# Every second half chunk of layer 1's modulation summed on GpSimd instead of TensorE

## The diff under test

Of the 16 half chunks, the even ones stay on TensorE, now in every third step from step 4 on, and all from slot 0. The odd ones are loaded into slot 1; GpSimd multiplies the 8 blocks of 256 columns by `cond` in place and adds them in three halving steps, into one of two parts of `rstd`. TensorE turns these sums into columns in steps 8, 11, 15, 18, 22, 25, 29 and 32. Slot 1 is loaded again when the fourth of GpSimd's steps on it is done. The high parts of the first two output weight tiles are made in steps 28 and 34 instead of 28 and 30.

```diff
--- before.py
+++ after.py
@@ -42,7 +42,8 @@
 LATE = 2 * D // T
 HALVES = 4 * D // HALF
 VALUE_STEPS = KD // 2
-HALF_AT = [VALUE_STEPS + m for m in range(3 * HALVES // 2) if m % 3 < 2]
+ROWS_AT = [VALUE_STEPS + 3 * m for m in range(HALVES // 2)]
+SUMMED_AT = [2 * VALUE_STEPS + 7 * m // 2 for m in range(HALVES // 2)]
 OUT_AHEAD = 4
 C_Q, C_KV, C_QI, C_KI = 0, HEADS * HD, HEADS * HD + RANK, HEADS * HD + RANK + IH * ID
 C_WI = C_KI + ID
@@ -438,6 +439,11 @@
 
         late_bank = (3, 4, 5, 2)
 
+        def half_sum(n):
+
+            q = n // 2 % 2 * HALF
+            return rstd[:, q:q + HALF]
+
         def out_raw(m):
 
             if 2 <= m < 2 + OUT_AHEAD:
@@ -720,21 +726,26 @@
                         mm.then_inc(psum_full[b], 1)
 
                 def half_rows(n):
-                    pe.wait_ge(sem(f"half_loaded{n % 2}"), 16 * (n // 2 + 2))
+                    pe.wait_ge(sem("half_loaded0"), 16 * (n // 2 + 2))
                     take(7)
                     for k in range(KD):
                         r = 32 * (k % 4)
-                        mm = nc.tensor.matmul(bank[7][r:r + 32, 0:HALF], cond[:, k, :], half_ring[:, n % 2, k, :],
+                        mm = nc.tensor.matmul(bank[7][r:r + 32, 0:HALF], cond[:, k, :], half_ring[:, 0, k, :],
                                               start=(k < 4), stop=(k >= KD - 4))
                     mm.then_inc(psum_full[7], 1)
 
                 def half_columns(n):
-                    pe.wait_ge(psum_free[7], base[7] + VALUE_STEPS + n + 1)
+                    if n % 2:
+                        pe.wait_ge(sem("half_summed"), 4 * (n // 2) + 4)
+                    else:
+                        pe.wait_ge(psum_free[7], base[7] + VALUE_STEPS + n // 2 + 1)
+                    part = half_sum(n) if n % 2 else half_part
                     for c in range(2):
                         col = HALF + 2 * D // P + 2 * n + c
-                        mm = nc.tensor.matmul(bank[7][:, col:col + 1], half_part[:, c * P:(c + 1) * P], ones[:, 0:1],
+                        mm = nc.tensor.matmul(bank[7][:, col:col + 1], part[:, c * P:(c + 1) * P], ones[:, 0:1],
                                               start=True, stop=True)
-                    return mm
+                    if n % 2:
+                        mm.then_inc(sem("halves_turned"), 1)
 
                 def outputs(hp):
                     b = 6
@@ -777,12 +788,12 @@
                     if m < VALUE_STEPS:
                         values_tile(2 * m)
                         values_tile(2 * m + 1)
-                    if m - 1 in HALF_AT:
-                        mm = half_columns(HALF_AT.index(m - 1))
-                        if m - 1 == HALF_AT[-1]:
-                            mm.then_inc(sem("halves_turned"), 1)
-                    if m in HALF_AT:
-                        half_rows(HALF_AT.index(m))
+                    if m - 1 in ROWS_AT:
+                        half_columns(2 * ROWS_AT.index(m - 1))
+                    if m in SUMMED_AT:
+                        half_columns(2 * SUMMED_AT.index(m) + 1)
+                    if m in ROWS_AT:
+                        half_rows(2 * ROWS_AT.index(m))
 
                 out_tile(0, KD - 2, KD)
                 for m in range(1, KD):
@@ -1180,8 +1191,10 @@
                              ).then_inc(sem(f"half_loaded{s}" if n in (2, 3) else f"ada_loaded{s}"), 16)
 
             def load_half(n):
-                if n >= 2:
-                    sp.wait_ge(psum_full[7], marks["heads"][7] + VALUE_STEPS + n - 1)
+                if n >= 2 and n % 2:
+                    sp.wait_ge(sem("half_summed"), 4 * (n // 2))
+                elif n >= 2:
+                    sp.wait_ge(psum_full[7], marks["heads"][7] + VALUE_STEPS + n // 2)
                 sp.dma_start(half_ring[:, n % 2, :, :],
                              ada_w[1, :, 2 * D + n * HALF:2 * D + (n + 1) * HALF].rearrange("(k p) c -> p k c", p=P)
                              ).then_inc(sem(f"half_loaded{n % 2}"), 16)
@@ -1616,6 +1629,22 @@
             in_low(13)
             ada_sums(9)
             in_low(14)
+            def half_sums(n):
+
+                pool.wait_ge(sem("half_loaded1"), 16 * (n // 2 + 2))
+                part = half_ring[:, 1, :, :]
+                nc.gpsimd.tensor_tensor(part, part, cond[:, :, 0:1].to_broadcast([P, KD, HALF]), ALU.mult
+                                        ).then_inc(sem("half_summed"), 1)
+                for step, width in enumerate((4, 2, 1)):
+                    pool.wait_ge(sem("half_summed"), 4 * (n // 2) + step + 1)
+                    if width == 1 and n > 3:
+                        pool.wait_ge(sem("halves_turned"), n // 2 - 1)
+                    to = part[:, 0:width, :] if width > 1 else half_sum(n).unsqueeze(1)
+                    nc.gpsimd.tensor_tensor(to, part[:, 0:width, :], part[:, width:2 * width, :], ALU.add
+                                            ).then_inc(sem("half_summed"), 1)
+
+            for n in range(1, HALVES, 2):
+                half_sums(n)
             for s in range(2):
                 pool.wait_ge(sem(f"high_done{s}"), marks["attn_out"][f"split{s}"] + 1)
                 nc.gpsimd.tensor_tensor(aw[:, s, 1, :, :], w_ring[:, s, :, :], aw[:, s, 0, :, :].bitcast(F32), ALU.subtract
@@ -1974,10 +2003,13 @@
                         nc.scalar.activation(o_hi[:, hp, :], bank[6][:, :], ACT.Copy).then_inc(sem("ao_high"), 1)
                     for j in (2 * m, 2 * m + 1) if m < VALUE_STEPS else ():
                         evac(6 + j % 2, vA[:, j // 2, (j % 2) * T:(j % 2 + 1) * T])
-                    if m in HALF_AT:
+                    if m in ROWS_AT:
                         evac(7, half_part[:, :], bank[7][:, 0:HALF])
-                    if m in (HALF_AT[-1] + 2, HALF_AT[-1] + 4):
-                        out_high((m - HALF_AT[-1]) // 2 - 1)
+                    if m == ROWS_AT[-1] + 3:
+                        out_high(0)
+                    if m == PAIR_STEPS + LAG - 1:
+                        act.wait_ge(sem("half_summed"), 4 * (HALVES // 2))
+                        out_high(1)
                 for m in range(2, KD):
                     out_high(m)
 
@@ -2538,7 +2570,7 @@
                     if m >= TT + LAG + 1 and (m - LAG - 1) % TT == 0:
                         output_low((m - LAG - 1) // TT - 1)
                 output_low(KD - 1)
-                dve.wait_ge(sem("halves_turned"), 1)
+                dve.wait_ge(sem("halves_turned"), HALVES // 2)
                 nc.vector.tensor_copy(mods[:, 1, 0:G_M], adab[:, 1, 0:G_M])
                 nc.vector.tensor_tensor(mods[:, 1, G_M:], bank[7][:, HALF + G_M:HALF + 6 * KD], adab[:, 1, G_M:], ALU.add
                                         ).then_inc(sem("mods_ready"), 1)
```

## What the kernel has to compute

```python
cond = jax.nn.silu(c)
for layer in range(DEPTH):
    mod = cond @ ada_w[layer] + ada_b[layer]
    sh_m, sc_m, g_m, sh_f, sc_f, g_f = jnp.split(mod, 6, axis=-1)
    h = modulate(rms_norm(x), sh_m, sc_m)
    ...
    x = x + g_m[:, None, :] * mix
    h = modulate(rms_norm(x), sh_f, sc_f)
    x = x + g_f[:, None, :] * peer_ffn(...)
```

## The kernel as it stood

| | |
|---|---|
| time, median of 3 | 3538.48 us (3535.4 to 3541.85) |
| span of the profiled execution | 3545.4 us |
| TensorE busy (matmul) | 3445.5 us, 97% |
| VectorE busy | 2618.3 us, 74% |
| ScalarE busy | 1782.3 us, 50% |
| GpSimd busy | 1146.3 us, 32% |
| TensorE busy from 200 to 260 us (head loop) | 60.0 of 60 us |
| GpSimd busy from 200 to 260 us | 0.0 us |
| TensorE busy from 265 to 280 us (end of the loop) | 11.3 of 15 us |

### Profiler output for the unedited kernel

The page is one execution under the profiler, slowest core; times in us unless marked ns, Lnnn a source line. Parts: engine busy times, 40 slices in busy tenths (PEclk is TensorE's granted clock), DMA queues, the critical chain, the costliest instruction groups (busy, mean ns, idle before and its releaser), DMA issues.

```text
span 3545.4 us, 62942 instructions
## 1 busy us (share of the span) xinstructions
PE 3445.5 (97%) x20002; PEld 3168.1 (89%) x20002; DVE 2618.3 (74%) x4805; ACT 1782.3 (50%) x3234; POOL 1146.3 (32%) x866
## 2 busy tenths in 40 slices
PE   7998999999999999998999999999999999999998
PEld 5656899999999999997776787799999999999998
DVE  5864768579987888886888443567569996888886
ACT  3474355567773333336884233445557775333333
POOL 0302342534441222223663002443434442222222
PEclk9999999999999999999999999999999999999999
DMA  8463355889999999992557642345699999999995
GB/s 301 139 207 120 100 164 172 283 307 361 371 381 371 347 346 343 352 346 74 171 174 204 163 134 78 88 127 172 213 342 317 374 378 367 358 339 339 339 341 209
DMA packets 519872, 914.10 MB, mean 258 GB/s; under 512 B 70352, under 2 KB 359248, under 8 KB 511312
## 3 DMA queue, kind: packets, MB, share of 16 engines
q1 hardware_dynamic: 446032, 644.23, 53.1%
q0 software_dynamic: 73728, 268.47, 21.2%
HBM read 782.54 MB, written 130.02 MB: 257 GB/s over the span
## 4 chain that ended last, share of the span: by engine, by line
PE 84%; ACT 5%; DVE 4%; DMA 3%; issue 2%; SPq 1%; POOL 0%; DVEq 0%; ACTq 0%
PE bank L835 10%; PE bank L833 10%; PE bank L834 10%; PE bank L905 10%; PE bank L906 10%; PE bank L907 10%; PE bank L881 5%; PE bank L1060 2%; PE bank L498 2%; PE bank L1069 1%; DMA w_ring<-b_w_in 1%; DVE oh L2738 1%; PE bank L617 1%; PE bank L844 1%; PE bank L1134 1%
## 5 line engine op out<-in xcount | busy, mean ns | idle before, releaser
L833 PE MATMUL bank<-hx,hl 128*128 128x384 f32 (+1 forms) x2304 | 797.9, 346 | 0.8 <-POOL hl L1649 0.8
L835 PE MATMUL bank<-hx,hl 128*128 128x384 f32 (+1 forms) x2304 | 786.0, 341 | 0.0
L834 PE MATMUL bank<-hx,hl 128*128 128x384 f32 (+1 forms) x2304 | 785.5, 341 | 0.0
L905 PE MATMUL bank<-W,hl 128*128 128x384 f32 x2016 | 681.2, 338 | 6.3 <-DVE W L2776 6.3
L907 PE MATMUL bank<-W,hl 128*128 128x384 f32 x2016 | 680.8, 338 | 0.0
L906 PE MATMUL bank<-W,hl 128*128 128x384 f32 x2016 | 680.7, 338 | 0.0
L1672 POOL DMA_INDIRECT rows<-p_v,erow x256 | 262.0, 1024 | 860.7 <-DVE xtok L2783 838.7
L1672 POOL DMA_INDIRECT rows<-p_u,erow x256 | 358.1, 1399 | 405.9 <-DVE rows L2709 368.0
L1996 ACT ACTIVATE hl<-hT 128x1024 fp32r<-128x1024 f32 x272 | 287.7, 1058 | 364.8 <-PE bank L907 318.8
L1996 ACT ACTIVATE hl<-w_ring 128x1024 fp32r<-128x1024 f32 x272 | 287.5, 1058 | 347.5 <-PE bank L907 313.5
L833 PEld LDWEIGHTS bank<-hx,hl 128*128 128x128 f32 x2304 | 434.2, 188 | 11.1 <-POOL hl L1649 1.0
(11 more groups left out here) (386 smaller groups left out, 5540.1 us busy)
## 6 DMA issues: line engine op xcount, KB each, us to landing
w_ring<-p_u_t SPq DMA_DIRECT2D x128, 512.0 KB, 5.4
hT<-p_u_t SPq DMA_DIRECT2D x128, 512.0 KB, 6.1
w_ring<-p_v SPq DMA_DIRECT2D x128, 512.0 KB, 6.3
hT<-p_v SPq DMA_DIRECT2D x128, 512.0 KB, 6.8
act_scratch<-hT SPq DMA_DIRECT2D x256, 192.0 KB, 4.3
g_scratch<-gst SPq DMA_DIRECT2D x48, 1024.0 KB, 6.9
gg<-g_scratch SPq DMA_DIRECT2D x64, 768.0 KB, 7.3
ua<-act_scratch SPq DMA_DIRECT2D x256, 192.0 KB, 5.6
```

The source lines that it names most:

```text
L833: nc.tensor.matmul(bank[s][:, c:], hi, hx[:, 0, k, c:], start=(k == 0), stop=False)
L834: nc.tensor.matmul(bank[s][:, c:], hi, hx[:, 1, k, c:], start=False, stop=False)
L835: mm = nc.tensor.matmul(bank[s][:, c:], lo, hx[:, 0, k, c:], start=False, stop=(k == KD - 1))
L905: nc.tensor.matmul(bank[j][:, P:], hi, W[:, s, 0, :], start=first, stop=False)
```

## Expected

TensorE was taken to bound the head loop up to about 265 us; the slot's rounds would start the last slice at 313 instead of 288.75, so 3,538.5 + 24, about 3,563 us, range 3,550 to 3,577.

## On the chip

The edit cost 0.81% of the run time.

The changed kernel takes 3,566.73 us (median of 6, 3,560.15 to 3,577.47), the kernel before 3,538.43 us (median of 6, 3,532.45 to 3,546.39) on the same chip. The ratio is 1.0081, with a 95% interval from 1.006 to 1.0103: slower by 28 us. The span of the profiled execution went from 3,545.4 to 3,569.7 us.

The account below looks back on a forecast made before the run.

Parts of the forecast that it names:

- The direction, the size and the place: Slower, chance 0.88: the head loop's last slice starts 24 us later, and the output projection and everything after move by that.
- The terms of the chain: Odd halves in slot 1: 5.4 us for a load to land plus 9.0 us of GpSimd passes, 14.4 us a round.
- Four passes: GpSimd's product and three sums per odd half: 4.7, 2.35, 1.28 and 0.65 us, 9.0 us per half, 72 us in all.
- The second sum: Its load waits behind the first even reload until 197.1, lands in 7.9 us, sums in 9.0; done at 214.5.
- A round: Load and four passes on slot 1 repeat every 14.4 us, while TensorE asks for a sum every some 10 us.
- the last sum: GpSimd's sum of the last odd half: six further rounds of 14.4 us after 214.5 end at 301.
- The step that failed: TensorE waits in order for the last sum at step 32 of 35; the last slice starts at 313, not 288.75.
- The two terms of that way: After the last sum: 2.35 us for the output weights' low half, 9.6 us from first output product to last slice.
- The rival: GpSimd's passes and loads fit within 10 us per half, no wait arises, 8 us come off: 3,530 us; chance faster 0.06.
- The gain of 8 us: In TensorE's head loop, 8 of 16 row passes of 1.00 us each are taken out; the column turns stay.

## Looking back

### Why the prediction was right, and what it left out

The main cause: the sums that went to GpSimd slow the head loop in two ways, and in the timed runs either of them alone costs about as much as the whole change, 28 us. One is a chain: all odd half chunks go through one slot of the ring, where load and sum take turns, 13.7 us a round, and the loads of the even ones, for which TensorE waits, stand behind in SyncE's queue. The other is a hold: VectorE's plain scalings from SBUF to SBUF (of `nmx` and `prob`) do not proceed while a pass on GpSimd runs; one over two elements took 2.38 us instead of 0.17.

With the whole computation kept, a second slot alone, which leaves the hold, left the kernel at 1.0078 times the time before (1.0053 to 1.0103). One slot with the scalings issued in a form that also sums its output, which is not held, leaves the chain and left it at 1.0081 (1.0059 to 1.0103). Both together brought it to 0.9993 (0.9976 to 1.001), and that form in the kernel before made no difference (0.9999). In the profiled loops, from the rows of step 4 to the last slice of the first output tile, the hold alone cost 22.2 us, the chain alone 19.4, and the change 27.2.

- **The direction, the size and the place were right.** 3,563 us was forecast for a reason that the runs bear out: the odd halves share one slot, load and sum take turns, the loop is longer, and the output projection starts later. In the profiled execution the last slice of the first output tile starts 25.7 us later by the clock of the trace (24 were forecast).
- **The terms of the chain were near.** Four passes were put at 9.0 us and took 8.3 (204.06 to 212.39): the product over 2,048 elements took 3.62 us where 4.7 was estimated from additions of two full tiles; the sums took 2.35, 1.33 and 0.80. The second sum was put at 214.5 us (the terms given for it, 197.1 + 7.9 + 9.0, make 214.0) and ended at 212.4. A round was put at 14.4 us and took 13.7, so the last sum ended at 294.4 us, not at 301.
- **The step that failed: that TensorE waits for the last sum at step 32, and the rest follows at its old pace.** The trace shows no wait of TensorE for a sum. It waited for the even halves' loads, which SyncE issues behind the odd ones and which had no part in the forecast: the rows of step 25 came at 275.56 us, 0.04 us after the load landed. The last sum was done 9 us before TensorE turned it into columns at 303.4. That the last slice still came out within 2 us of the forecast shift is chance: the sums ended 7 us earlier than forecast, and the way from there to the last slice was 20.1 us instead of 12. The two terms of that way were right, 2.35 us for the low half of the output weights and 9.6 from the first output product to the last slice. The 8.2 us between them were not foreseen; in them TensorE still worked through the last steps of the loop, which came late with the even loads and with held scalings (the `nmx` at 286.59 took 3.08 us).
- **The term that was missing: the hold on VectorE.** GpSimd's passes were taken to cost nobody else anything, though the trace of the kernel before already had an `nmx` of 1.95 us beside a pass on GpSimd. VectorE's scalings in the loop took 58 us after (17.7, 17.0, 14.9, 4.4 and 4.3 by shape) and 29 before (7.3, 7.1, 6.5, 4.3 and 3.4). From step 25 to the last slice the change needs 38.9 us; with the scalings in a form that is not held, and all else the same, it needs 31.8, the kernel before 31.6.
- **The rival was wrongly conditioned.** The rival forecast said that 3,530 us follow if passes and loads fit within 10 us per half. With a second slot, load and sum no longer took turns (the four passes are 8.3 us), and the time stayed at 1.0078 of before, because the hold remained.
- **The gain of 8 us shows in the profiled loop only.** With neither chain nor hold the loop of one execution was 7.0 us shorter where product and sums were left out and 3.6 us shorter with the whole computation. In the timed runs, whose intervals are 6 to 9 us to either side, it does not show.

That the two causes do not add up can be read from the rows, but was not tested: both let TensorE run dry in the same steps, and a round of 13.7 us leaves VectorE 5.4 us, during each load, in which nothing holds it. What stays open is why one slot with the unheld form is timed 27 us slower than the kernel before (3,567.19 us against 3,539.97) while its profiled loop is only 19.4 us longer; 21 us is the lower end of its interval, and its profiled execution was the shortest of nine.

### What to carry to other kernels

Before work is moved to GpSimd, look at what VectorE runs at that time: in this kernel scalings of the plain form, from SBUF to SBUF, stood still for as long as a GpSimd pass lasted, and a long pass held a two-element instruction as well as a large one. The same scalings in the form that also sums its output were not held. Look for a hold among the durations, since no list of waits shows it on VectorE. Count a moved task in full, load, passes and the return of its buffer, as one round, and look at what else stands in the queue behind its load. When two causes are each enough for a loss, taking one away wins next to nothing; only the run without both tells that they are the causes.

### What the runs showed of the hardware

- The hold goes both ways, and the shorter instruction loses more. VectorE's `nmx` went from 0.17 us to as much as 3.08 beside the product over 2,048 elements on GpSimd. The product took 3.62 us in seven of its eight rounds, and 3.82 where it began at 272.14 us, 0.15 us after a scaling of `prob` had begun; beside scalings in the unheld form it took 3.62 or 3.63 every time. In the kernel before, a GpSimd pass of 2.35 us took 2.46 where it began 0.17 us after a scaling.
- Instructions of VectorE with an operand in PSUM kept their time (the maxima over 512 logits 688 ns on average after, 687 before).
- Additions on GpSimd over 16 elements, run in place of the sums, took 0.18 to 0.20 us each, one behind the other (38 in 6.8 to 7.6 us), where an addition over 256 took 0.73; so work in short pieces has a price of its own.
- A TensorE that waits lost clock too. The windows of the run after (busy us of PE, PEld, DVE, ACT and POOL, granted TensorE clock, DMA share, GB/s):

```profile
250.00:260.00 10.00, 4.64 (x32) 3.09 (x30) 8.11 (x27) 6.54 (x22) 4.42 (x4) 0.88 0.59 183
260.00:270.00 10.00, 7.12 (x40) 2.67 (x40) 2.30 (x8) 2.24 (x7) 6.75 (x4) 0.61 0.29 85
```

TensorE was busy for 4.64 of the first 10 us and then waited on, 6.58 us in all, for the rows of step 22. In the next 10 us the granted clock was 0.61 of full speed on average, most of them at the lower of its two levels (1.2 GHz against 2.4); in the kernel before it was 1.00 all through the loop. The rows of a half then took 1.94 us instead of 1.00. By an estimate from all such windows between 230 and 310 us (0.83, 1.00, 0.88, 0.61, 0.73, 0.93, 0.58 and 0.90), the lower level held for some 31 us. How much of the 28 us this makes up was not separated from the waits.
